# Pooling items mixed evenly among the gates, first w_in tiles read at the end of the input stage, and N evicted by VectorE

**Trace summary.** How to read it: one execution, slowest core, us unless ns; L and a number is a source line. 1 busy time by engine, 2 the same in 40 slices (tenths; PEclk the granted TensorE clock), 3 DMA queues, 4 the chain that set the end, 5 groups by cost and what they waited for, 6 DMA issues and landing times.

```text
span 4394.8 us, 109345 instructions; the slowest of 8 cores (4366.0 to 4394.8 us)
## 1 busy us (share of the span) xinstructions
PE 3655.1 (83%) x45300; PEld 1806.1 (41%) x45300; DVE 2631.1 (60%) x6508; ACT 1634.8 (37%) x3302; POOL 218.4 (5%) x347
## 2 busy tenths in 40 slices
PE   1288878789999999998798978777888888888688
PEld 1134434344444444444343434333444444444233
DVE  3336676665666566663455765667766666676345
ACT  2333434344444444442001443434444444444001
POOL 2100000000000000001000000000000000000010
PEclk9889999999999999999899989889999999999899
DMA  9931212032434343336846342112222222222693
GB/s 176 132 63 34 42 24 48 20 65 56 85 63 83 70 76 71 71 67 130 182 99 156 138 129 48 32 30 47 38 47 40 47 53 40 49 48 53 128 174 134
DMA packets 238735, 339.55 MB, mean 77 GB/s; under 512 B 83456, under 2 KB 192288, under 8 KB 229792
## 3 DMA queue, kind: packets, MB, share of 16 engines
q0 software_dynamic: 137136, 170.81, 26.3%
q1 hardware_dynamic: 88624, 149.16, 10.7%
q10 hardware_dynamic: 12480, 12.58, 1.0%
HBM read 431.96 MB, written 71.32 MB: 115 GB/s over the span
## 4 chain that ended last, share of the span: by engine, by line
PE 56%; DVE 17%; issue 11%; ACT 8%; DMA 4%; POOLq 1%; POOL 1%; DVEq 1%; ACTq 0%; SPq 0%
PE pb L106 40%; PE pF L106 8%; PE pR L106 7%; DMA big<-yabT 2%; DVE big L1577 2%; ACT big L1111 2%; POOLq L513 1%; ACT big L1113 1%; DVE big L1414 1%; DVE big L1373 1%; DVE big L1418 1%; ACT big L1148 1%; DMA big<-w_in 1%; POOL big L1737 1%; ACT big L1043 1%
## 5 line engine op out<-in xcount | busy, mean ns | idle before, releaser
L106 PE MATMUL pb<-big 128*128 128x512 bf16 (+4 forms) x10608 | 2556.7, 384 | 274.8 <-DMA big<-yabT 60.4
L106 PEld LDWEIGHTS pb<-big 128*128 128x128 bf16 (+2 forms) x10608 | 938.3, 99 | 1354.1 <-issue 267.6
L106 PE MATMUL pF<-big 64*64 64x64 bf16 (+2 forms) x16104 | 606.8, 211 | 12.9 <-DVE big L1376 6.6
L106 PE MATMUL pR<-big 64*64 64x64 bf16 (+1 forms) x13080 | 491.8, 204 | 112.7 <-DVE big L1418 96.9
L106 PEld LDWEIGHTS pF<-big 64*64 64x64 bf16 (+1 forms) x16104 | 381.6, 110 | 407.0 <-issue 267.4
L106 PEld LDWEIGHTS pR<-big 64*64 64x64 bf16 (+1 forms) x13080 | 314.4, 110 | 423.3 <-DVE big L1418 186.6
L1558 DVE TENSOR_TENSOR big<-big 128x512 f32<-128x512 f32 x224 | 154.0, 691 | 312.1 <-ACT big L1120 216.2
L1148 ACT ACTIVATE big<-pb 128x512 f32<-128x512 f32 x240 | 143.9, 600 | 367.3 <-PE pb L106 367.3
L1373 DVE TENSOR_TENSOR big<-pF,big 128x512 bf16<-128x512 f32 x256 | 176.3, 689 | 166.0 <-PE pF L106 165.7
L1042 ACT ACTIVATE big<-pF 128x512 bf16<-128x512 f32 x256 | 152.7, 596 | 298.5 <-PE pF L106 297.8
L1043 ACT ACTIVATE big<-pR 128x512 bf16<-128x512 f32 x320 | 190.4, 595 | 166.0 <-PE pR L106 166.0
(11 more groups left out here) (212 smaller groups left out, 3661.0 us busy)
## 6 DMA issues: line engine op xcount, KB each, us to landing
big<-w_in POOLq DMA_DIRECT2D x162, 512.0 KB, 5.9
big<-w_ada POOLq DMA_DIRECT2D x96, 512.0 KB, 8.9
big<-x SPq DMA_DIRECT2D x32, 1024.0 KB, 8.6
sgT<-big SPq DMA_DIRECT2D x192, 128.0 KB, 2.5
big<-sgT SPq DMA_DIRECT2D x192, 128.0 KB, 6.4
big<-w_out POOLq DMA_DIRECT2D x32, 512.0 KB, 27.4
xmid<-big SPq DMA_DIRECT2D x16, 1024.0 KB, 4.9
yabT<-big SPq DMA_DIRECT2D x96, 128.0 KB, 2.2
```

Of the source, the lines that this page charges most:

```text
L106: return self._carry(self.e.matmul(out, lhsT, rhs, start=start, stop=stop))
```

**Old kernel.**

| what | value |
| --- | --- |
| median time of 3 runs | 4393.19 us (4385.29 to 4414.07) |
| profiled execution, its time | 4396.34 us |
| its span on the slowest core (core 5) | 4394.8 us |
| TensorE matmul busy | 3655.1 us (83%) |
| VectorE busy | 2631.1 us (60%) |
| ScalarE busy | 1634.8 us (37%) |
| granted TensorE clock, core 5 | 0.947 |

**Task.**

```python
mod = silu(c) @ w_ada[l] + b_ada[l]; shift, scale, gate = split(mod, 3)
h = rmsnorm(x, g_pre[l]) * (1 + scale) + shift
u_a, z_a, shifted, gate_a, gate_b = split(h @ w_in[l])          # 10368 columns
y_a = pool_mean_minus_self(u_a, windows 2, 4, 8, 16)            # 4 groups of 256 channels
y_a = (y_a @ w_pool[l]) * pool_scale[l] * silu(z_a)
r, k, v, z_b, w_lo, a_lo = split(token_shift(shifted, mu[l]))
decay, a = from_lora(w_lo, a_lo)
S_t = S_{t-1} (diag(decay_t) + (-kk_t)^T (kk_t a_t)) + v_t^T k_t ;  o_t = S_t r_t
y_b = (groupnorm(o) + bonus) * silu(z_b)
merged = sigmoid(gate_a) * (y_a @ w_br_a[l]) + sigmoid(gate_b) * (y_b @ w_br_b[l])
x = x + gate * rmsnorm(merged @ w_out[l], g_post[l])
```

**Modification.** Three parts. In `dense_plan` the 16 pooling items (u and z) of a layer stood ahead of its 32 gate items; now one stands ahead of every second gate item. In layer 0 the buffers of the input stage are renamed, so that the places of the first w_in tiles are free earlier: the lora tile goes to the place of `pw[3]`, and it, three projection tiles and the first four items are read by `pool_input` as soon as the sixth and seventh group of w_ada have been used; `pw[3]` gets its own tile after the lora matmuls. In F, the copy of N squared moves from ScalarE to VectorE, with a semaphore `Ni` of its own for TensorE; the copy of M squared stays on ScalarE.

```diff
--- before.py
+++ after.py
@@ -136,11 +136,13 @@
     items = []
     for l in range(2):
         tbs = range(4) if l == 0 else (2, 3)
-        its = []
+        its, pool = [], []
         for g in range(4):
-            its += [("u", g, 0), ("u", g, 1), ("z", g, 0), ("z", g, 1)]
+            pool += [("u", g, 0), ("u", g, 1), ("z", g, 0), ("z", g, 1)]
         ad = [(0, j) for j in range(32, 48)] + [(1, j) for j in range(48)] if l == 0 else []
         for c in range(32):
+            if c % 2 == 0:
+                its.append(pool[c // 2])
             its.append(("g", c, 0))
             its += [("a", la, j) for (la, j) in ad[2 * c:2 * c + 2]]
         dl = []
@@ -407,6 +409,7 @@
     mtmp = [bA.take([128, 128], F32) for _ in range(3)]
     bA.off = HSZ
     wch = [bA.take([128, 16, 512], BF16) for _ in range(3)]
+    wch = [wch[1], wch[2], wch[0]]
     xt = [bA.take([128, D], F32) for _ in range(3)]
     xnb = [bA.take([128, D], BF16) for _ in range(2)]
     junk0 = bA.take([128, D], BF16)
@@ -649,6 +652,8 @@
             else:
                 if i == 1:
                     e.wait_ge(S("P0"), s + 1)
+                if i < 5:
+                    e.wait_ge(S("Ni"), 4 * s + i)
                 e.wait_ge(S("Mi"), 5 * s + i)
             if i < 4:
                 for (h, c) in u2:
@@ -867,6 +872,10 @@
 
         return (8 * (a_ + 1)) if l == 0 else 32 + 4 * (a_ + 1)
 
+    def lo_place(l):
+
+        return M[0].pw[3] if l == 0 else M[1].dw[0]
+
     def pe_lora_down(e, l):
         m = M[l]
         e.wait_ge(S("loW"), 16 * (l + 1))
@@ -875,7 +884,7 @@
             if tb >= 2:
                 e.wait_ge(S("loE"), 4 * l + tb - 1)
             for kt in range(NKT):
-                ins = e.matmul(bank, m.dw[0][:, kt, :], hT[l][:, kt, tb * W:(tb + 1) * W], start=kt == 0, stop=kt == NKT - 1)
+                ins = e.matmul(bank, lo_place(l)[:, kt, :], hT[l][:, kt, tb * W:(tb + 1) * W], start=kt == 0, stop=kt == NKT - 1)
             ins.then_inc(S("loP"), 1)
         if l == 1:
             e.wait_ge(S("wmvd"), 16)
@@ -1038,8 +1047,6 @@
         elif 3 <= pt <= 7:
             i = pt - 3
             b_ = (i + 1) % 2
-            if i < 4:
-                e.activation(out=m.mN[b_], in_=FAu, func=AF.Copy)._wait_ge(S("sqN"), 4 * s + i + 1)
             e.activation(out=m.mM[b_], in_=FCu, func=AF.Copy)._wait_ge(S("sqM"), 5 * s + i + 1).then_inc(S("Mi"), 1)
         elif pt == 9:
             if s > 0 and is_full(s - 1):
@@ -1363,12 +1370,16 @@
             e.tensor_tensor(out=m.mI[1], in0=m.mN[0], in1=ms3["id"], op=ALU.add).then_inc(S("P0"), 1)
         elif pt == 2:
             e.tensor_tensor(out=m.mM[0], in0=Fu[:, :, 0:64], in1=ms3["sl"], op=ALU.mult)._wait_ge(S("gA"), s + 1).then_inc(S("M0"), 1)
-        elif 4 <= pt <= 7:
+        elif 3 <= pt <= 7:
             i = pt - 3
             a_, b_ = i % 2, (i + 1) % 2
-            if i == 1:
+            if i <= 1:
                 e.wait_ge(S("P0"), s + 1)
-            else:
+            if i < 4:
+                e.tensor_copy(out=m.mN[b_], in_=FAu)._wait_ge(S("sqN"), 4 * s + i + 1).then_inc(S("Ni"), 1)
+            if i == 0:
+                return
+            if i > 1:
                 e.wait_ge(S("Pi"), 4 * s + i - 1)
             e.tensor_tensor(out=m.mI[b_], in0=FBu, in1=m.mI[a_], op=ALU.add)._wait_ge(S("mulP"), 5 * s + i).then_inc(S("Pi"), 1)
         elif pt == 8:
@@ -1748,6 +1759,13 @@
                 e.wait_ge(S("adamm"), cg - 2)
             for j in range(4):
                 load_tile(e, wch[cg % 3][:, :, j * 128:(j + 1) * 128], w_ada[0, cg * 4 + j], "wch%d" % (cg % 3))
+        e.wait_ge(S("adamm"), 6)
+        load_tile(e, lo_place(0), w_in[0, LO0 // 128], "loW")
+        for ni in range(3):
+            load_tile(e, M[0].pw[ni], w_in[0, WBASE[NAMES[ni]] // 128], "pw%d" % ni)
+        e.wait_ge(S("adamm"), 7)
+        for it in range(NDW[0]):
+            load_item(e, it)
 
     def load_item(e, it):
         l, kind, a_, b_ = items[it]
@@ -1760,22 +1778,26 @@
 
     def pool_main(e, l):
         m = M[l]
-        load_tile(e, m.dw[0], w_in[l, LO0 // 128], "loW")
         if l == 1:
+            load_tile(e, lo_place(1), w_in[l, LO0 // 128], "loW")
             e.dma_start(out=m.wmvd, in_=w_mvd[0].rearrange("(kt p) n -> p kt n", p=128)).then_inc(S("wmvd"), 16)
-        for ni in range(4):
-            load_tile(e, m.pw[ni], w_in[l, WBASE[NAMES[ni]] // 128], "pw%d" % ni)
+            for ni in range(4):
+                load_tile(e, m.pw[ni], w_in[l, WBASE[NAMES[ni]] // 128], "pw%d" % ni)
         e.dma_start(out=m.lw[0:64, :], in_=w_du[l]).then_inc(S("lw"), 16)
         e.dma_start(out=m.lw[64:128, :], in_=w_au[l]).then_inc(S("lw"), 16)
         if l == 1:
             for q in range(4):
                 e.dma_start(out=m.wmvu[q * 32:(q + 1) * 32, :], in_=w_mvu[0]).then_inc(S("wmvu"), 16)
         e.dma_start(out=m.wpl, in_=w_pool[l, 0].rearrange("(ck p) d -> p ck d", p=128)).then_inc(S("wpl"), 16)
-        first = [it for it in range(len(items)) if items[it][0] == l][:NDW[l]]
-        for it in first[1:] + first[:1]:
-            if it == first[0]:
-                e.wait_ge(S("loP"), 4 * (l + 1))
-            load_item(e, it)
+        if l == 0:
+            e.wait_ge(S("loP"), 4)
+            load_tile(e, m.pw[3], w_in[0, WBASE[NAMES[3]] // 128], "pw3")
+        else:
+            first = [it for it in range(len(items)) if items[it][0] == l][:NDW[l]]
+            for it in first[1:]:
+                load_item(e, it)
+            e.wait_ge(S("loP"), 8)
+            load_item(e, first[0])
         barrier(e, "pool")
         for P in periods:
             if P["l"] != l:
```

**After the run.** The kernel now needs 1.5% more time.

The change made the kernel slower: ratio to the kernel before 1.0151, with a 95% interval of 1.0107 to 1.0196, about 66 us on 4,390. The profiled execution is the one of 4457.14 us, with a span of 4455.6 us on its slowest core.

The account below looks back on a forecast made before the run. TensorE's fixed order of matmuls was taken to bound the main stage, other engines costing time only where it idles. The terms 35 + 10 + 4 - 4 gave 45 us, from 4,393 to 4,348 us; range 4,305 to 4,395 us.

Parts of the forecast that it names:

- The term for N, "4 us lost": In F, 256 copies of N squared, 152.7 us, move from ScalarE to VectorE; balance put at 4 us lost.
- The mixing, 35 us in layer 0 and 10 in layer 1: Main stages: spreading pooling items among gates cuts TensorE's early idling, gaining 35 of at most 60 us and 10 of 24.
- The early reads of w_in tiles, 4 us: Start of layer 0: hiding the first w_in load and shortening Pool's barrier leaves about 4 us gain, as another barrier waits.
- The strongest way to the other side: Late layer 0: VectorE, 5 points busier everywhere, brings early idling to half that stretch, costing 50 us, for some 4,440 us.
- The chance of 0.07: Whole kernel: the forecast's chance that the change makes it slower by over 1%.

**Why the prediction was wrong.**

The forecast was 45 us faster, 4,348 us; the kernel became about 66 us slower. The main cause is that VectorE, instead of ScalarE, copies N squared out of PSUM, 256 times at 686 ns. With that copy alone put back on ScalarE, the main stages of the two layers together fell by 47.9 us (1872.7 + 1511.7 to 1854.1 + 1482.4); with only the pooling items put back in the old order they fell by 24.7 us, to 1853.7 + 1506.0. With both put back, and only the early reads of w_in tiles left, they took 1841.8 + 1473.8 us.

**The term for N, "4 us lost", is the step that failed most.** The prediction reasoned that TensorE did not wait for the copies on ScalarE, that about as much busy time moves to VectorE, and that a freer ScalarE nearly balances a later VectorE. The first of these holds: no wait of TensorE for that copy is among the rows of the kernel before. The balance does not: the cost was 44 us in the old order of items and 48 us in the mixed one. VectorE was only 67% busy in the periods of layer 1, but not evenly: in the middle of a period (points 4 to 6 of its 13) it works without a gap, and TensorE waits for the end of that block. Take one period of layer 1 with gates alone, in the old order of items. In the kernel that has only the early reads of w_in tiles, VectorE's timeline (start us, us, instruction) ends a stretch that began at 3526.38 us with

```profile
3534.90 0.69 DVE L1564 TENSOR_TENSOR big<-big 128x512 f32<-128x512 f32 x1
3535.51 0.68 DVE L1379 TENSOR_TENSOR big<-pF,big 128x512 bf16<-128x512 f32 x1
3536.11 0.68 DVE L1502 TENSOR_TENSOR big<-big,pb 128x512 f32<-128x512 f32 x1
```

and in the same period with the copy of N on VectorE as well (L1378), a stretch that began at 3566.22 us, with

```profile
3575.94 0.69 DVE L1568 TENSOR_TENSOR big<-big 128x512 f32<-128x512 f32 x1
3576.55 0.68 DVE L1378 CAST big<-pF 128x512 bf16<-128x512 f32 x1
3577.15 0.68 DVE L1383 TENSOR_TENSOR big<-pF,big 128x512 bf16<-128x512 f32 x1
3577.75 0.68 DVE L1506 TENSOR_TENSOR big<-big,pb 128x512 f32<-128x512 f32 x1
```

From the start of the stretch to the last row it is 9.7 us in the first and 11.5 us in the second: three copies at 0.6 us each. TensorE, which needs that last product, waited 1.23 us for it in the first and 1.83 us in the second:

```profile
3536.84 2.00 PE L106 MATMUL pb<-big 32*128 32x512 bf16 x8 [1.23 <-DVE big L1502]
```
```profile
3578.48 3.70 PE L106 MATMUL pb<-big 32*128 32x512 bf16 x8 [1.83 <-DVE big L1506]
```

An extra instruction on VectorE costs this even when nothing depends on it: with N copied by ScalarE and an add of 688 ns, whose result nobody uses, at its place on VectorE, 31 periods of layer 1 took 1385.5 us against 1355.2 without the add. In the period shown the length of the copies explains the delay. Over the stage VectorE also stood longer at these places, waiting for TensorE's N squared (101.4 us for the add alone, 126.2 us for copy and add); what share of the loss that makes is open. The relief of ScalarE seems worth about 10 us: the kernel with the unused add, in which ScalarE keeps its copies, lost that much more.

**A second part of the same cost was not in the sum at all.** Of the 29.1 us that the copy of N added to these 31 periods in the old order (1355.23 to 1384.33 us), only 17.4 us are idle time of TensorE; for the other 11.7 us the same 17,203 matmuls were busy longer (1124.48 against 1112.77 us), with the mean granted clock at 0.92 instead of 0.93. The last section shows such a stretch.

**The mixing, 35 us in layer 0 and 10 in layer 1, had the wrong sign.** The prediction took TensorE's larger share of idle time early in a layer as what bunched pooling items cost, and counted somewhat over half of that excess in layer 0 as gone once they are spread. The early gain came: with the items mixed but N on ScalarE, the first 12 periods of layer 0 took 635.5 us instead of 694.1. But the items took their cost along: the 19 periods after them took 1042.6 us instead of 975.3. In layer 1 the same kernel gained 46.0 us and lost 44.7. So spreading the items returned nothing. Mixing was a net loss of 21 us with N on ScalarE and of 25 us with N on VectorE. Most of the 21 us lies at its end: the last pooling items, with their waits for the product of the gate z, now stand in the periods that drain the recurrence, which cost 9.6 us in layer 0 and 6.7 us in layer 1. With a pooling item ahead of each of the first 16 gates instead of every second one of 32, both came back, and the kernel took 4379.10 us. With N on VectorE the 31 periods of layer 0 before that end lose some 7 us to the mixing as well; why stays open.

**The early reads of w_in tiles, 4 us, came out as forecast.** The barrier that ends the input stage did wait for the new transfers, and of the main stage's earlier start about 5 us remained, with the other two parts put back (median span of a core 4369.5 against 4374.8 us).

**The strongest way to the other side** was named: VectorE, busier everywhere, brings the early rate of idling to half of the late stretch, for some 4,440 us. The time is near what was measured, in part by luck: it put 50 us on the late stretch of layer 0, where TensorE's idle time did grow by 62.6 us, but it had nothing for layer 1, whose main stage makes 36.3 us of the loss. The chance of 0.07 for a slower kernel was too low for a step whose only backing was an average of busy time.

**What to carry to other kernels.**

An engine that is 60 to 67% busy on average, as VectorE here, has no spare time where it works in blocks for whose end another engine waits; before moving work onto it, look at the stretch that ends in the wait and ask which instructions stand ahead of the awaited one in its program order. Work that was spread evenly kept its cost here, and it cost most at the end of the list, where the recurrence drains. An instruction of the same length in the same place, whose result nobody uses, is a cheap way to tell whether an operation costs by its place on the engine or by what depends on it; to tell its length from the wait ahead of it takes a second one that waits for nothing.

**What the runs showed of the hardware.**

Where TensorE's waits grew, its matmuls could take longer too. In the period of layer 1 shown above, windows of the period and of 3 us in it (length, busy us and instructions of TensorE, its weight loads, VectorE, ScalarE and Pool, granted clock, DMA share, GB/s), with only the early reads of w_in tiles:

```profile
3517.37:3558.17 40.80, 35.70 (x608) 18.09 (x606) 28.62 (x76) 19.81 (x39) 1.20 (x2) 1.00 0.23 45
3535.37:3538.37 3.00, 1.77 (x17) 0.77 (x12) 2.68 (x5) 0.28 (x1) 0.00 (x0) 1.00 0.00 0
3538.37:3541.37 3.00, 3.00 (x51) 1.42 (x50) 1.82 (x3) 1.66 (x3) 0.00 (x0) 1.00 0.00 0
```

and with the copy of N on VectorE as well:

```profile
3557.44:3602.55 45.11, 38.61 (x608) 18.93 (x606) 31.10 (x81) 17.77 (x35) 1.20 (x2) 0.92 0.20 41
3575.44:3578.44 3.00, 0.67 (x18) 0.47 (x16) 2.93 (x8) 0.41 (x1) 0.00 (x0) 0.89 0.00 0
3578.44:3581.44 3.00, 2.96 (x7) 0.98 (x8) 1.25 (x2) 0.00 (x0) 0.00 (x0) 0.50 0.00 0
3581.44:3584.44 3.00, 3.00 (x38) 1.44 (x37) 1.22 (x2) 1.65 (x3) 0.00 (x0) 0.50 0.00 0
3584.44:3587.44 3.00, 3.00 (x29) 1.30 (x27) 2.93 (x6) 0.01 (x1) 0.00 (x0) 0.98 0.03 12
```

TensorE, which had two waits for VectorE there (0.54 and 1.83 us) instead of one (1.23 us), was busy for 0.67 of 3 us where it had been busy for 1.77, and the granted clock then stood at 0.50, the lower of its two levels (1.2 GHz), for the next 6 us. Eight matmuls of 512 columns took 3.70 us there and 2.00 us at full clock. The whole period grew from 40.80 to 45.11 us, of which 2.91 us are busy time of the same 608 matmuls (35.70 to 38.61 us). The Trainium skill, TensorE: Matmul & The Clock Gate, "What's actually happening", says that the throttled state is the default and that activity releases it. This stretch agrees: the clock was back, at 0.98, after 6 us in which TensorE was busy for 5.96. That it fell because of the longer waits was not tested by itself.

The barriers in which Pool takes part (each engine drains, adds to a semaphore and waits for the others) ended only when Pool's last DMA had landed. After the lora matmuls of layer 0, in the kernel before, Pool issued its last transfer at 243.5 us with others still arriving; it took 11.1 us to land, and the barrier ended at 255.2. In the changed kernel a single one, issued at 239.9 us, took 6.2 us, and the barrier ended at 246.3. At the end of the input stage of the changed kernel the last landing was at about 222 us, and the barrier ended at 222.9.
